# Waiting for each scatter's landing on GpSimd, directly behind its issue, in an expert loop

**Profiler page.** How to read it: one execution, slowest core, us unless ns; L and a number is a source line. 1 busy time by engine, 2 the same in 40 slices (tenths; PEclk the granted TensorE clock), 3 DMA queues, 4 the chain that set the end, 5 groups by cost and what they waited for, 6 DMA issues and landing times. The chain is left out here.

```text
span 2662.7 us, 65008 instructions
## 1 busy us (share of the span) xinstructions
PE 2548.7 (96%) x27889; PEld 2178.4 (82%) x27889; DVE 1512.0 (57%) x2310; ACT 1306.0 (49%) x2252; POOL 378.2 (14%) x360
## 2 busy tenths in 40 slices
PE   6999999999999999989999999999999999999997
PEld 5998998877767776779988998888888888888786
DVE  4566665443045655544444444563324889898886
ACT  4655562322134434434444444562221788877775
POOL 0112122331000000001212221200000122222221
PEclk9999999999999999999999999999998999999999
DMA  4234253222123224112221201154354899999994
GB/s 115 81 116 147 100 178 126 77 100 80 42 92 101 72 78 157 60 49 77 58 63 52 69 22 35 50 142 125 100 213 174 320 387 397 393 388 384 379 382 140
DMA packets 156695, 407.45 MB, mean 153 GB/s; under 512 B 18351, under 2 KB 98929, under 8 KB 144137
## 3 DMA queue, kind: packets, MB, share of 16 engines
q1 hardware_dynamic: 142729, 365.66, 38.7%
q0 software_dynamic: 9216, 25.19, 3.3%
q10 hardware_dynamic: 4480, 12.72, 1.2%
HBM read 331.60 MB, written 80.28 MB: 155 GB/s over the span
## 5 line engine op out<-in xcount | busy, mean ns | idle before, releaser
L2705 DVE TENSOR_TENSOR ex_wL<-wx,ex_wH 128x2048 fp32r<-128x2048 f32 x192 | 435.3, 2287 | 51.2 <-ACT ex_wH L2613 50.0
L2613 ACT CAST ex_wH<-wx 128x2048 fp32r<-128x2048 f32 x192 | 363.9, 1908 | 121.1 <-PE ex_bank L2495 67.8
L2493 PE MATMUL ex_bank<-ex_wH,ex_xTH 128*128 128x512 f32 x512 | 202.4, 395 | 0.6 <-DVE ex_xTL L2710 0.6
L2495 PE MATMUL ex_bank<-ex_wL,ex_xTH 128*128 128x512 f32 x512 | 199.9, 390 | 0.0
L2494 PE MATMUL ex_bank<-ex_wH,ex_xTL 128*128 128x512 f32 x512 | 199.3, 389 | 0.0
L721 PE MATMUL ph_acc<-ph_wH,uH 128*128 128x512 f32 (+1 forms) x416 | 167.3, 402 | 0.0
L413 PE MATMUL pf_acc<-uH,pf_wH 128*128 128x348 f32 x648 | 160.9, 357 | 6.3 <-DVE pf_wL L535 6.3
L721 PE MATMUL ph_acc<-ph_wH,uL 128*128 128x512 f32 (+1 forms) x416 | 164.4, 395 | 0.0
L721 PE MATMUL ph_acc<-ph_wL,uH 128*128 128x512 f32 (+1 forms) x416 | 163.8, 394 | 0.0
L1633 POOL TENSOR_TENSOR rw_Q<-rw_M,maskn 116x104 f32<-116x104 f32 x80 | 32.4, 406 | 814.8 <-DVE rw_M L1675 814.8
L413 PE MATMUL pf_acc<-uL,pf_wH 128*128 128x348 f32 x648 | 138.9, 323 | 0.0
(11 more groups left out here) (423 smaller groups left out, 6869.4 us busy)
## 6 DMA issues: line engine op xcount, KB each, us to landing
wx<-in_expert_w_gate SPq DMA_DIRECT2D x32, 2048.0 KB
wx<-in_expert_w_up SPq DMA_DIRECT2D x32, 2048.0 KB
wx<-in_expert_w_down SPq DMA_DIRECT2D x32, 2048.0 KB
fw<-in_w_in SPq DMA_DIRECT2D x27, 512.0 KB, 21.4
hw<-in_w_in SPq DMA_DIRECT2D x40, 256.0 KB
mb_gt<-s_pT SPq DMA_DIRECT2D x16, 512.0 KB, 3.5
gw<-in_w_in SPq DMA_DIRECT2D x15, 512.0 KB, 4.4
s_pT<-at_gev SPq DMA_DIRECT2D x30, 256.0 KB, 2.1
```

Of the source, the lines that this page charges most:

```text
L2493: nc.tensor.matmul(out, aH, bH, start=first, stop=False)
L2495: return nc.tensor.matmul(out, aH, bL, start=False, stop=last)
L2613: nc.scalar.copy(wH[:, w, part], raw(j, s)[:, part]).then_inc(w_high, 1)
L2705: nc.vector.tensor_tensor(wL[:, w, part], raw(j, s)[:, part], wH[:, w, part], ALU.subtract).then_inc(w_low, 1)
```

**Starting point.**

- median of three: 2666.28 us (2664.44 to 2673.22)
- profiled execution: time: 2664.44 us
- profiled execution: span: 2662.7 us
- granted TensorE clock: 0.993
- TensorE busy: 2548.7 us (96%)
- GpSimd busy: 378.2 us (14%)
- first and last scatter of the experts start at: 2098.2 and 2653.8 us

**Task.**

```python
def hierarchical_moe(x, wg, bg, we, be, w_gate, w_up, w_down):
    ...
    xp = jnp.concatenate([x, jnp.zeros((1, d), x.dtype)], axis=0)
    xb = xp[buf_t].reshape(n_blocks, MOE_BLOCK, d)

    def expert_block(args):
        xblk, e = args
        hid = jax.nn.silu(xblk @ w_gate[e]) * (xblk @ w_up[e])
        return hid @ w_down[e]

    yb = lax.map(expert_block, (xb, block_e))
    y = jnp.zeros((n_tok + 1, d), f32).at[buf_t].add(yb.reshape(cap, d).astype(f32) * buf_g[:, None])
    return y[:n_tok].astype(x.dtype)
```

**Patch.** GpSimd now waits for the landing of scatter n directly behind its issue, and so ahead of the next gather, in place of ahead of scatter n + 1. The last of the 32 scatters goes into the loop, ahead of the wait for `over_ready`. The wait of SyncE for all scatters at its end is taken out, and so is the separate wait in the overflow branch, which `scatter` now holds.

```diff
             overflow(0)
-            sp.wait_ge(scattered, 16 * NE)
 
         @block.gpsimd
         def _(pool):
...
             def scatter(n):
                 pool.wait_ge(y_added, n + 1 + OPEN)
-                if n > 0:
-                    pool.wait_ge(scattered, 16 * n)
                 pool.indirect_dma_start(c.out[0], bass.IndirectOffsetOnAxis(ap=to[:, n:n + 1], axis=0), y[:, n % 2, :], None,
                                         bounds_check=SEQ - 1, oob_is_err=False, compute_op=ALU.add).then_inc(scattered, 16)
+                pool.wait_ge(scattered, 16 * n + 16)
...
-            for n in range(NE - 1):
+            for n in range(NE):
                 if n + 4 < NE:
                     pool.wait_ge(x_turned, n + 3 + OPEN)
                     gather(n + 4)
                 scatter(n)
             pool.wait_ge(over_ready, 1 + OPEN)
             used = pool.alloc_register("ex_pool_used")
-            scatter(NE - 1)
...
                     gather(n + NE)
                     scatter(n + NE)
-                    pool.wait_ge(scattered, 16 * (n + NE) + 16)
                     overflow(n + 1)
```

**Forecast.** The prediction took TensorE to set the pace of the expert stage, with the new waits off the path. Its sum was +0.5 us, from the end, on 2666.3: 2667 us expected, range 2660 to 2675.

**Effect.** Slower: a run takes 0.77% more time than it did.

The changed kernel took 2687.42 us (median of five, 2682.76 to 2689.55) against 2666.28 us: 1.0077 of before, 95% interval 1.0058 to 1.0094. Its profiled execution took 2675.94 us, with a span of 2674.2 us.

A forecast was written before the change was run, and what follows sets the result against it.

The forecast's parts named there:

- landings stay where they are: Scatters in the expert stage: each still lands 13.4 us after its issue, so the new waits are off the path.
- 2 us of slack: GpSimd's loop: the later gather ends at 2131.4, still 2 us ahead of the next scatter's release at 2133.63.
- The rival: Gather and scatter in one queue: landing 17 us, GpSimd loop 19 us, end near 2680 us; slower had chance 0.12.
- The end of the stage: After the last landing: the wait moves from SyncE to GpSimd, before register load and branch, adding about 0.5 us.
- The few tenths: Stage end: the wait for the overflow block count, now behind the last scatter, may give back a few tenths.
- The 5 us by which the gather moves at first: Next gather: 2124.58 to about 2129.5, costing nothing since TensorE reads its rows only two experts after the releasing turn.
- TensorE sets the pace at 17.75 us: Expert stage: TensorE is busy 17.73 of 18.00 us and an expert takes 17.75 us, the distance of two scatters.

**Why the prediction was wrong.**

**The main cause.** In the changed kernel GpSimd runs gather, scatter and landing one after the other, and the round takes 19.2 us where, in the first half of the stage, TensorE needs a new block every 17.74 us: 1.45 us for the gather's issue and 0.30 us to the scatter's, 17.2 us from there to its landing, 0.3 us to the next gather. Once the double buffers have used up their slack, TensorE waits for gathered rows (19 waits, 22.2 us in all, in a table where it had none), and its busy time falls from 100.00 to 94.44 us in the same 100 us. With this loop alone, and the end of the old kernel, the kernel took 2683.3 us, 14.7 us over the old one (ratio 1.005); that is the larger part of the 21 us. The end of the change alone took 2674.1 us, 5.5 us over.

**The step that failed: "landings stay where they are".** The prediction took the landing of 13.4 us from the old trace, where gathers went out 9 us ahead of a scatter, and moved the gather to 4 us ahead of it without letting the landing change. That left 2 us of slack. In the changed kernel's first such round, with the gather 4.35 us ahead, the landing was already 16.2 us, 2.8 more, and the next gather's issue took 2.7 us where the old trace had 1.9; the slack was gone in one round. From then on the scatter followed the gather as soon as it could, in the steady state 1.75 us after it; the landing became 17.2 us, 3.8 more, and the round 1.5 us longer than a block of TensorE.

**What lengthens the landing.** The order in the queue: with the gather issued 2.2 us behind each scatter, and the wait for the landing kept, landings were 13.3 us and scatters 17.74 us apart. With the old loop and the gather held back until just ahead of the scatter the landing was 17.2 us, as in the changed kernel. So it is a gather issued just ahead that lengthens the landing; that both are in flight at once doesn't do it. The scatter doesn't wait for the whole rest of the gather: a gather was used 11.6 us after its issue, so some 9.9 us of it were left when the scatter followed 1.75 us behind it (an estimate from these two intervals), and the landing grew by 3.8. Why by that much stays open. By the Trainium skill, page "DMA: Bandwidth & Descriptors", section "Two DMAs through the same engine are not ordered", descriptors of one queue of a DMA engine start in order but are pipelined; the trace agrees on the order, with 13.3 us for the scatter that goes first and 17.2 us for the one that goes second.

**Neither half is enough.** The long landing alone, with a next gather that doesn't wait for it, left scatters 17.7 us apart through the first half of the stage and a profiled stage of 563.5 us against 564.5. The wait behind each scatter, with a landing of 13.3 us, also left them 17.74 us apart there. Only the two together make a round over 17.74 us. The medians of these two kernels were still 5 and 7 us over that of before. Of the 7, 3.4 are the end of the stage, and most of the rest lies where weights arrive late; the 5 aren't explained, and the profiled execution of that kernel was its fastest, without them.

**The rival was named and underrated.** The prediction itself had priced this very mechanism, "if that lengthens the landing from 13.4 to 17 us", at 19 us for a round and 2680 us for the kernel, and gave slower a chance of 0.12. It came out at 17.2 us, 19.2 us and 2687.4 us. Against it stood nothing but the unchanged landing, and the slack it had to hold was 2 us of 17.75. Of the 7 us missing in its price, 3.6 are the end of the stage and some 2.7 the loop, which lost 16.4 us and not 14; the profiled stage is also 1 us short of the medians' 21.

**The end of the stage was sized at 0.5 us and measured 3.5.** The register load and the branch, which the prediction counted, are 0.5 us of it, as it said: with them out from behind the landing the tail was 12.0 us in place of 12.5. Most of the other 3 us is the drain with which GpSimd closes the stage. Beside the flight of the last scatter it ended 2.7 us behind the landing; started behind the landing it takes 5.28 us and ends 5.5 us behind it. The prediction's sum has no term for this instruction, and it had moved the wait to an engine that was already the last to finish. The few tenths that it hoped to gain from the wait for the overflow count didn't come: the last scatter was released by `y` in either kernel.

**What was right.** The 5 us by which the gather moves at first were absorbed by the two buffers of `x`: TensorE first waited for rows at 2275.6, more than nine rounds after the first scatter. The loss came from the rounds that followed, in which the lag grows by the excess of every round until the slack is gone.

**The size.** Between the third and the 28th scatter, 25 rounds, the changed kernel took 2612.1 - 2126.8 = 485.3 us and the old one 2585.9 - 2133.6 = 452.3 us, 33 us less. Half of it came back at the end: the scatters that lagged then followed at 14.0 and 7.0 us, there being no gather ahead of them, and 16.4 us were left at the last. (The prediction's rival had 27 times 1.3 us of lag, of which the double buffers would absorb about 20.) The lag didn't grow evenly. Early rounds took up to 20.7 us, with gather issues of up to 3.0 us. And the prediction's premise that TensorE sets the pace at 17.75 us held only for the first half of the stage: ScalarE waits 49.3 us in all for weights, all but 0.4 of them behind 2400 us, and from 2417.6 to 2567.2 us the eight rounds of the old loop took 18.7 us each, so an excess of 1.5 us in a round shrank there to half a microsecond. The stretch in which the prediction read TensorE as busy for 17.73 of 18.00 us lies in that half.

**What to carry to other kernels.**

A landing time read from a trace belongs to the order in which its queue was filled: before a wait is moved so that two DMAs of one queue go out back to back, expect a longer landing of the second (here 2.8 us more with the first 4.35 us ahead, 3.8 more with 1.75, and none with 9), and compare the sum of the whole round with the period of the engine that sets the pace. A slack of 2 us in 17.7 is not room for that. Check the pace of that engine over the whole stage, not over one pair of instants. A wait at the end of a stage belongs on an engine with nothing to do behind it: list what closes the stage on each engine, the sequencer's instructions too, and see which of them now start only behind the landing.

**What the runs showed of the hardware.**

- An indirect scatter with addition landed 13.3 us after its issue beside full weight loads (DMA share 0.99 to 1.01) and 5.7 to 6.2 us after it as the last DMA of the kernel. A gather issued 4.35 us ahead of it made the 13.3 us 16.2, one issued 1.75 us ahead 17.2; one issued 2.2 us behind it left it at 13.3 us.
- The issue of the scatter took GpSimd 1.55 to 2.35 us in the kernel before. Directly behind a gather it took mostly 3.0 us in the changed kernel, but often 1.59 us in the old loop with the gather held back, so the order alone doesn't set it. A scatter with an issue of 1.59 us (at 2167.90) landed after 16.9 us, one with 3.10 us (at 2147.36) after 17.0, so the long issue isn't what makes the long landing.
- GpSimd's closing drain took 5281 ns in all five kernels where it starts behind the last landing, and 7.5 to 8.3 us in the three where it starts beside the last scatter, ending 2.7 us behind the landing.
